# Token-mixer stages placed at half steps of the feed-forward products by a table

**Profiler page.** The page is one execution under the profiler, slowest core; times in us unless marked ns, Lnnn a source line. Parts: engine busy times, 40 slices in busy tenths (PEclk is TensorE's granted clock), DMA queues, the critical chain, the costliest instruction groups (busy, mean ns, idle before and its releaser), DMA issues.

```text
span 2815.8 us, 41626 instructions; the slowest of 8 cores (2783.8 to 2815.8 us)
## 1 busy us (share of the span) xinstructions
PE 2508.2 (89%) x13314; PEld 1182.5 (42%) x13314; DVE 1390.7 (49%) x2534; ACT 925.2 (33%) x1649; POOL 199.8 (7%) x292
## 2 busy tenths in 40 slices
PE   4999838995899898899999899899899899899999
PEld 2444314442344444444444444444444444444444
DVE  4653326523347447447357357357357357243343
ACT  2212201121243443443444444344434433312221
POOL 1001100000100100100000000000000000100000
PEclk9999969998999999999999999999999999999999
DMA  9799986429977687675573573573563654666563
GB/s 268 190 222 220 227 163 217 169 79 215 239 237 200 173 243 193 179 243 170 173 255 129 174 252 125 182 242 129 179 234 131 209 190 143 192 217 238 180 205 124
DMA packets 136209, 545.72 MB, mean 194 GB/s; under 512 B 16416, under 2 KB 18720, under 8 KB 123424
## 3 DMA queue, kind: packets, MB, share of 16 engines
q1 hardware_dynamic: 129328, 499.45, 53.9%
q0 software_dynamic: 6096, 43.52, 10.9%
q10 hardware_dynamic: 576, 0.09, 0.0%
HBM read 517.83 MB, written 94.90 MB: 218 GB/s over the span
## 4 chain that ended last, share of the span: by engine, by line
PE 60%; DVE 14%; DMA 11%; issue 7%; ACT 3%; another core or an unknown queue 2%; POOL 1%; SPq 1%; DVEq 1%; ACTq 0%; POOLq 0%
PE psum_all L518 15%; PE psum_all L487 14%; PE psum_all L495 14%; DMA xre<-x 5%; PE psum_all L547 3%; DMA x2s<-lnf 3%; PE psum_all L540 3%; DVE Sf L1144 3%; PE psum_all L634 2%; PE psum_all L556 2%; PE psum_all L442 1%; POOL ost L1400 1%; PE psum_all L558 1%; DVE xn L986 1%
## 5 line engine op out<-in xcount | busy, mean ns | idle before, releaser
L487 PE MATMUL psum_all<-hF,fw 128*128 128x512 bf16 x2288 | 565.8, 390 | 111.2 <-DVE tg L1035 89.2
L495 PE MATMUL psum_all<-hF,fw 128*128 128x512 bf16 x2288 | 547.6, 383 | 0.0
L518 PE MATMUL psum_all<-fw,act 128*128 128x512 bf16 x2288 | 527.8, 386 | 6.5 <-DMA fw<-w_ffn 5.0
L813 ACT ACTIVATE tg<-psum_all 128x512 f32<-128x512 f32 x352 | 209.6, 596 | 772.7 <-PE psum_all L487 750.7
L1035 DVE SCALAR_TENSOR_TENSOR tg<-tg,psum_all 128x512 f32<-128x512 f32 x352 | 240.6, 683 | 281.9 <-ACT tg L813 281.1
L487 PEld LDWEIGHTS psum_all<-hF,fw 128*128 128x128 bf16 x2288 | 218.4, 100 | 374.4 <-issue 160.6
L495 PEld LDWEIGHTS psum_all<-hF,fw 128*128 128x128 bf16 x2288 | 226.1, 99 | 277.9 <-issue 14.3
L518 PEld LDWEIGHTS psum_all<-fw,act 128*128 128x128 bf16 x2288 | 224.9, 99 | 279.1 <-issue 29.8
L1041 DVE SCALAR_TENSOR_TENSOR act<-tg,psum_all 128x512 bf16<-128x512 f32 x352 | 241.3, 685 | 83.3 <-PE psum_all L495 71.7
L1170 DVE TENSOR_TENSOR lnf<-psum_all,G 128x1024 f32<-128x1024 f32 x32 | 39.2, 1224 | 246.2 <-ACT lnf L909 246.2
L634 PE MATMUL psum_all<-mw,catT 128*128 128x512 bf16 x512 | 120.6, 390 | 21.8 <-DVE lnf L1170 21.7
(11 more groups left out here) (155 smaller groups left out, 2413.5 us busy)
## 6 DMA issues: line engine op xcount, KB each, us to landing
fw<-wf_s SPq DMA_DIRECT2D x320, 512.0 KB, 4.8
mw<-wm_s SPq DMA_DIRECT2D x56, 1024.0 KB, 7.2
fwe<-wf_s SPq DMA_DIRECT2D x96, 512.0 KB, 4.2
stg<-w_cond SPq DMA_DIRECT2D x36, 1024.0 KB, 10.5
xre<-x SPq DMA_DIRECT2D x36, 512.0 KB, 9.1
wf_s<-w_ffn POOLq DMA_DIRECT2D x17, 1024.0 KB, 12.2
xin<-x2s SPq DMA_DIRECT2D x34, 512.0 KB, 5.0
fw<-w_ffn POOLq DMA_DIRECT2D x32, 512.0 KB, 12.3
```

The source lines that it names most:

```text
L487: mt = P.matmul(bank(b), lhsT=w3[:, kk, 0:128], rhs=h[:, kk, :], start=(kk == 0), stop=(kk == 7))
L495: mt = P.matmul(bank(b + 1), lhsT=w3[:, kk, 128:256], rhs=h[:, kk, :], start=(kk == 0), stop=(kk == 7))
L518: mt = P.matmul(bank(tt), lhsT=acts[i][:, f, tt * 128:(tt + 1) * 128], rhs=wt[:, (f - f0) * 512:(f - f0 + 1) * 512], start=(f == 0), stop= ...
L813: A.activation(out=tg[(gi - 1) % 2][:], in_=bank(2 * (p % 2)), func=AF.Tanh, scale=0.5).then_inc(s_tanh, 1)
```

**Starting point.**

| what | us |
|---|---|
| median of 3 runs | 2821.77 (2820.34 to 2821.88) |
| the profiled execution, its own time | 2816.87 |
| its span, slowest core (core 1) | 2815.8 |
| spans of the 8 cores | 2783.8 to 2815.8 |
| PE busy in that span | 2508.2 (89%) |
| DVE, ACT, POOL busy | 1390.7, 925.2, 199.8 |

**Task.**

```
mod = silu(c) @ w_cond + b_cond                    # 9 vectors: sh, sc, gt for three sub-layers
h = rmsnorm(x) * (1 + sc1) + sh1
x = x + 0.5 * gt1 * rmsnorm((silu(h @ Wg1) * (h @ Wu1)) @ Wo1)       # inner width 2816
h = rmsnorm(x) * (1 + sc2) + sh2
aq, ak, av, hq, hf, hi, hg = split(h @ w_mix_in)
attn = sliding-window attention, 64-token chunks, own chunk and two before, rotary q and k, sinks
f = lb + (1 - lb) * sigmoid(hf);  k = 1 - f;  state = f * state + k * hi;  rec = rmsnorm(q . state) * silu(hg)
x = x + gt2 * rmsnorm(concat(attn, rec) @ w_mix_out)
h = rmsnorm(x) * (1 + sc3) + sh3
x = x + 0.5 * gt3 * rmsnorm((silu(h @ Wg2) * (h @ Wu2)) @ Wo2)
```

**Modification.** It replaces the hand-written slices by tables. A job now has 68 *half steps* h: 44 in the gate phase (behind the gate matmuls, 2f, and behind the up matmuls, 2f+1) and 24 in the out phase (each half chunk). `PE_AT`, `ACT_AT` and `DVE_AT` give each mixer stage a first half step and a distance: 11 half steps from tile to tile in the gate phase (10 before), 2 in the out phase. `gate_up` is split into `gate` and `up`, and `out_chunk` into halves, with `behind` after each on PE, `before` on ACT and DVE, `roots` on POOL. `state` on DVE stands at half step 9 of its tile, where it stood at the tenth; `mask`, `k2_make` and the others move likewise.

Four buffers `om` take the place of two; two of them lie over `cat`. ACT's square of the mixer's output writes into `qt` instead of `om`, with no wait for a store. The norm's transposes stand at half steps 44 to 46 and 57 to 59. `cat_T` and `mix_out` stand at half steps 48 to 55 (chunks 2 to 5), where they stood at chunks 0 to 4. G of a block uses banks Y0 and Y1 only, and its fourth tile moves into the next job (h = 1), with the second half of its `g_gate` on DVE at h = 1 and 3.

The residuals of a one-block job move from steps 0, 1, 3, 4 to 1, 7, 12, 18, those of a two-block job from 0 to 7 to 1, 4, 6, 9, 11, 14, 16, 19. The weight casts of jobs 2 to 5 move to steps listed in `CASTS`; the mixer's weight casts in job 1 keep their place. The conditioning sums of job 1 are spread over its whole length. The last tile of the second block's norm in job 1 (square, eps, norm) moves behind the first step's tanh. SP's loads of `xin`, of the mixer's residual and its stores move by one to three steps.

```diff
-        (5, [(1, "g", 2), (1, "g", 3), (1, "g", 4), (1, "g", 5)], (1, "g", 6), (1, "g", 7)),
-        (7, [(1, "g", 8), (1, "g", 9), (1, "g", 10), (1, "g", 11)], (1, "g", 12), (1, "g", 13)),
...
+        (5, [(1, "g", 4), (1, "g", 6), (1, "g", 8), (1, "g", 10)], (1, "g", 11), (1, "g", 12)),
+        (7, [(1, "g", 13), (1, "g", 15), (1, "g", 17), (1, "g", 19)], (1, "g", 20), (1, "g", 21)),
+        (6, [(1, "o", 0), (1, "o", 3), (1, "o", 6), (1, "o", 9)], (1, "o", 10), (1, "o", 11)),
+        (8, [(1, "o", 12), (1, "o", 15), (1, "o", 18), (1, "o", 21)], (1, "o", 22), (1, "o", 23))):
...
-RES_AT = {1: (0, 1, 3, 4), 2: (0, 1, 2, 3, 4, 5, 6, 7)}
+PE_AT = dict(qk=(0, 11), qkT=(3, 11), sc=(4, 11), pv=(6, 11), feat=(6, 11), k2T=(7, 11), st=(8, 11), rs=(9, 11), ro=(12, 11),
+             cat=(48, 2), mo=(49, 2), F=(50, 2))
+PE_NORM = {44: ("M", (0, 1)), 45: ("M", (2,)), 46: ("M", (3,)), 57: ("F", (0,)), 58: ("F", (1,)), 59: ("F", (2, 3))}
+PE_V = {60: 0, 61: 1, 62: 2, 63: 3}
+PE_G = {64: 0, 65: 1, 67: 2}
+ACT_AT = dict(vb=(1, 11), qc=(4, 11), ee=(3, 11), ex=(5, 11), yt=(7, 11), k2=(8, 11), sb0=(8, 11), sb=(11, 11), sq=(13, 11),
+              xsq=(5, 9), cc=(49, 2), ysq=(50, 2), ft=(51, 2))
+DVE_AT = dict(rope=(1, 11), an=(7, 11), qtl=(8, 11), dec=(5, 11), k2=(6, 11), state=(9, 11), scan=(10, 11), mask=(10, 11), rsum=(13, 11), rcat=(14, 11),
+              xeps=(6, 9), xn=(7, 9), forget=(52, 2), ms=(51, 2), mr=(53, 2))
...
+CASTS = {2: (14, 24, 29), 3: (4, 11, 18, 25, 30), 4: (4, 11, 18, 25, 30), 5: (4, 11, 18, 25)}
+WHEN = {}
+for _at, _tab in (("pe", PE_AT), ("act", ACT_AT), ("dve", DVE_AT)):
+    for _name, (_first, _dist) in _tab.items():
+        for _t in range(4):
+            WHEN[_at, _name, _first + _dist * _t] = _t
+
+RES_AT = {1: (1, 7, 12, 18), 2: (1, 4, 6, 9, 11, 14, 16, 19)}
...
-        om = [lb[:, 2 * i:2 * i + 2, :].rearrange("p a t -> p (a t)") for i in range(2)]
+        om = [at("om0", [128, D], F32, cat_off)[:], lb[:, 0:2, :].rearrange("p a t -> p (a t)"),
+              lb[:, 2:4, :].rearrange("p a t -> p (a t)"), at("om3", [128, D], F32, cat_off + 4096)[:]]
...
+            def behind(j, h):
+                m, mn = mixer_of(j), next_mixer(j)
+                if m is not None:
+                    T0 = 4 * m
+                    if h == 1:
+                        P.wait_ge(s_gu, T0 + 2)
+                        tokn(Y0, m, "G", 3, s_pg)
+                    t = WHEN.get(("pe", "ro", h))
+                    if t is not None:
+                        rec_out(T0 + t)
+                    t = WHEN.get(("pe", "qk", h))
+                    if t is not None:
+                        if t:
+                            P.wait_ge(s_st, 8 * (T0 + t))
+                        else:
+                            P.wait_ge(s_vc, T0 + 4)
+                        qk_proj(m, t)
...
-                    gate_up(j, f, i, p)
+                    gate(j, f, i, p)
+                    if i == NBK[j] - 1:
+                        behind(j, 2 * f)
+                    up(j, f, i, p)
...
-                        slice_g(j, f)
+                        behind(j, 2 * f + 1)
...
-                    if k > 3:
-                        A.wait_ge(X2S[T - 2][0], X2S[T - 2][1])
-                    A.activation(out=om[T % 2], in_=bank(X0, 2), func=AF.Square, accum_out=yst(T)[:, 0:1]).then_inc(s_ysq, 1)
...
+                        A.activation(out=qt[:].rearrange("p a t -> p (a t)"), in_=bank(X0, 2), func=AF.Square,
+                                     accum_out=yst(T0 + t)[:, 0:1]).then_inc(s_ysq, 1)
...
-                    if NBK[j] == 2 and j and p == 0:
+                        before(j, 2 * f)
+                    if NBK[j] == 2 and j and p == 1:
                         x_norm(NQ["F", j, 1], 3)
                     silu(j, f, i, p)
+                    if NBK[j] == 2 and j and p == 0:
+                        x_eps(NQ["F", j, 1], 3)
                     if i == NBK[j] - 1:
-                        mid_g(j, f)
+                        before(j, 2 * f + 1)
                     ffn_act(j, f, i, p)
                     if i == NBK[j] - 1:
-                        post_g(j, f)
+                        residuals(j, f)
+                        setup(j, f)
...
-                        if k in (4, 5):
-                            load_mres(m, k - 2)
-                        if 4 <= k <= 7:
-                            store_mres(4 * m + k - 4)
+                        if k in (6, 7):
+                            load_mres(m, k - 4)
+                        if 5 <= k <= 8:
+                            store_mres(4 * m + k - 5)
```

More of the change, by code:

```diff
@@ new lines, in behind @@
+                    if t is not None:
+                        if t:
+                            P.wait_ge(s_cc, T0 + t)
+                        else:
+                            P.wait_ge(s_cat2, 4 * (T0 + 4))
+                        cat_T(T0 + t)
+                    t = WHEN.get(("pe", "mo", h))
+                    if t is not None:
+                        if t:
+                            P.wait_ge(s_ym, T0 + t)
+                        elif mn is not None:
+                            P.wait_ge(s_hev, hev(NQ["M", mn], 7))
+                        else:
+                            P.wait_ge(s_st, 8 * (T0 + 4))
+                        mix_out(T0 + t)
@@ new lines, in behind @@
+                if mn is not None:
+                    T0 = 4 * mn
+                    t = WHEN.get(("pe", "F", h))
+                    if t is not None:
+                        if t:
+                            P.wait_ge(s_ft, T0 + t)
+                        else:
+                            P.wait_ge(s_hev, hev(NQ["M", mn], 7))
+                        feat(Y0, mn, "F", t, s_pf)
+                kind, d2s = PE_NORM.get(h, (None, None))
+                if kind == "M" and mn is not None:
@@ L845, in pre_g @@
                         A.activation(out=xx[:], in_=lb[:, t, :], func=AF.Exp, scale=-1.0).then_inc(s_xx, 1)
-                    elif r == 3 and t < 4:
+                    t = WHEN.get(("act", "qc", h))
+                    if t is not None:
+                        T = T0 + t
+                        A.wait_ge(s_qT, T + 1)
+                        A.activation(out=qkT[T % 3][:], in_=bank16(X0)[:, 0:640], func=AF.Copy).then_inc(s_qc, 1)
+                    t = WHEN.get(("act", "ex", h))
+                    if t is not None:
+                        T = T0 + t
                         for kb in ((0, 1) if T else (1,)):
@@ new lines, in before @@
+                kind, d0, d1 = ACT_H.get(h, (None, 0, 0))
+                if kind == "M" and mn is not None:
+                    h_move(NQ["M", mn], range(d0, d1), hM, 1)
+                elif kind == "F" and j < LAST:
+                    h_move(NQ["F", j + 1, 0], range(d0, d1), hF, 0 if JOBS[j + 1][0] == 0 else 2)
+                if h in FSQ and j < LAST:
+                    x_square(NQ["F", j + 1, 0], FSQ[h])
+                if j < LAST and NBK[j + 1] == 2 and h in (60, 62, 64):
+                    x_square(NQ["F", j + 1, 1], (h - 60) // 2)
@@ L1287, in post_g, with residuals @@
+                if mn is not None and h in DVE_G:
+                    g_gate(4 * mn + DVE_G[h])
+            def residuals(j, f):
                 if j and f in RES_AT[NBK[j - 1]]:
@@ L1694, in sp @@
                 SP.wait_ge(d_ob[k].h, 16 * d_ob[k].n)
-            for k in range(2):
+            for k in range(4):
                 SP.wait_ge(d_om[k].h, 16 * d_om[k].n)
```

570 lines of the change are left out of this document (305 added, 265 removed), and 2 rows, old and new, of the table MOD_FIN.

**Effect.** Faster: a run takes 6.7% less time than it did.

The changed kernel is faster: 0.933 of the time before, 95% interval 0.927 to 0.940, that is about 2633 us (single times 2621 to 2646) against 2822. Executions in which all cores of a die ran at a lower mean clock, two of the changed kernel's six (about 0.82) and some of the kernel before, are left out of every figure here. The forecast was 2575 with a range of 2515 to 2695: right in direction and inside the range, but the time is 58 us longer, and outside the likeliest case's own range (2515 to 2625).

What follows compares the result with a forecast made beforehand. PE was taken as the bound, losing time to waits for a late DVE and to the lower clock. From 2815.8, 152 (jobs 3 to 10), 57 (job 1) and 34 (job 2) gave 2572.8; stated 2575, range 2515 to 2695.

Steps and rivals of the forecast that it cites:

- the likeliest case: Whole kernel: the change works as summed, 2575 us with its own range 2515 to 2625; chance 0.58.
- The clock term: Jobs 3 to 10: of at most 49 us lost on PE to the lower clock, 37 taken as coming back.
- the term of the waits kept: Jobs 3 to 10: 24 us of PE's waits stay, 3 a job, with bounds 0 and 80.
- 2 us to spare: Out phase of jobs 3 to 10: G's third projection, behind residual, store and logarithm, still has 2 us to spare.
- The wait then has 2 us of slack: Gate phase of jobs 3 to 10: PE's wait for state gets 2 us of slack where 1.26 were missing.
- The 9.6 us ahead of job 1 go: Before job 1: 9.6 us of waits vanish, as the ACT square waiting for a late xin stands behind the first tanh.
- The 14 us of clock: Job 1: PE's time lost to the lower clock, 17 us at most, 14 taken as coming back.
- B: Rival: transfers decide; job 1 keeps its 45 us, job 2 its 30, the out phase its 80; 2666 us; chance 0.10.
- A: Rival, gate phase: DVE becomes the bound, a tile takes 28.5 us against 26.9; 2645 us; chance 0.17.
- C: Rival, mixer jobs: the chain through state stays as long and waits only move to other lines; 2684 us; chance 0.08.
- D: Rival: PE, dense on all eight cores, gets less clock; each tenth of its work at 1.2 GHz costs 242 us; chance 0.04.
- the 20 us more that the rule would have given: Job 1: with a chunk beside the casts taking about twice its time, no stall remains, 20 us more gain; not adopted.

Runs made afterwards that it cites:

- The run with the residuals ahead: Changed kernel with the mixer's residual loads of tiles 2 and 3 and stores of tiles 0 and 1 ahead of V, G and Q on SP: 0.919.
- the two runs that spend half a step each: Changed kernel with tiles 10 half steps apart instead of 11: 0.944 of the kernel before; changed kernel with state at half step 10 instead of 9: 0.952.
- the repeated run: The changed kernel run once more without any edit: 0.930 of the kernel before, 2612 to 2618 us.
- the two edits together: Changed kernel with job 1's casts one at a time and the mixer's residual loads ahead of V, G and Q on SP: 0.912, 2563 to 2569 us, once 2592.

**Why the prediction was right, and where it missed.**

**Jobs 3 to 10, 152 forecast, 134 measured.** The clock term was right: PE's busy time fell from 1502.3 to 1464.2, 38 us for 37. The idle time fell from 138.9 to 42.8; 24 were to be kept, so the term of the waits kept is the one mis-sized, by 19. The place was named: SP's order holds the residuals, the store, the logarithm and with it G, "2 us to spare". The measured 18.3 us are that chain. The prediction took 5 us for each residual behind the mixer's weights; in job 4 DVE waited 16.27 and 14.12. The run with the residuals ahead took 27 us off these jobs on core 6: 9.9 of the 18.3, 5.0 of the waits for ACT's out squares, 3.8 of those for weight chunks; the rest, some 9, is not traced to a line (the granted clock is 1.00 there, 0.99 here).

**The slack of the state chain** was right in its result and wrong in its working. "The wait then has 2 us of slack" counted two gains, the eleventh half step and `state` standing half a step earlier. But the start of `state` is tied to PE's own step through tanh and `silu`, and the table also moved `qk_proj` half a step earlier, from behind the up matmuls (half step 1) to behind the gate's (half step 0). From `state` to the next `qk_proj` only one half step was won. Slack is 0.6 us, and the two runs that spend half a step each get the whole wait back: that one was enough was in part luck.

**The out phase**: the four buffers did what was worked out, some 50 us by the run with two; 47 was the sum of the two waits in the earlier trace rows.

**Job 1, 57 forecast, 21 measured.** Of the mechanism all came: the stall moved to weight chunks, 21.7 us where 20 were kept, and the run with one cast at a time shows the casts as its cause. Two steps failed. "The 9.6 us ahead of job 1 go": they did not, a wait of 6.03 for a weight chunk stands in their place, and job 0 is 4.9 longer ahead of it (the other runs built on the changed kernel had 6.4 to 9.2 there, one of them for DVE's `obb` as before). Still, the idle time of the job came out near its term, 30.6 us for the 28 kept; the miss is in the clock. The 14 us of clock were to come back, while PE's busy time rose from 254.8 to 273.8. By the repeated run the stretch at 0.81 makes 26 of these 33 us; it was in no row of the trace before. The repeated run, without it, stands about 40 us over the forecast instead of 58: 18 in the mixer jobs, most of the rest in jobs 0 to 2.

**Job 2, 34 forecast, 29 measured**: 14.8 us of waits kept for 12. But the cause was half wrong: the casts' place decides (180 to 186 us with the old cast steps and the residuals spread), and the residuals' place does nothing more (156 to 159 with the old residual steps and the casts late).

**The rivals.** The likeliest case's range ended at 2625, though its terms at their upper bounds give B's 2666; the 2633 measured lie above the one and below the other. A did not come: PE's waits for `silu` and `ffn_act` in jobs 3 to 10 are under 2 us, though A's 2645 is nearer to the measurement than the forecast: its time would have been right for a wrong reason. B came in part: transfers decide what is left in job 1 and in G's chain. C fell: the wait for state is at 1.2 us, though 0.6 us decide it. D came in a form that was not worked out: not a tenth of the work at 1.2 GHz, but one stretch of some 140 us at 0.81 on two cores. The Trainium skill, "TensorE: Matmul & The Clock Gate", Part 1, has a state of 13/16 (0.8125) for a die on which three cores run dense matmuls. The level agrees with the 0.81 of the windows; the condition does not in these profiles, as two cores of the die have it while the others run dense at 1.00, and in jobs 11 to 13 all eight run dense at 1.00.

The Trainium skill, "DMA: Bandwidth & Descriptors", section on queues, rings and completion order, says that a DMA engine takes turns between its queues packet by packet. By an estimate from it a chunk beside the casts would take about twice its time. Here a chunk took 8.4 us without casts, 24.1 with one at a time and 44.0 beside seven, so three and five times (the loads beside them differ too), and the rows decide: the 20 us more that the rule would have given in job 1 did not come.

**What to carry to other kernels.**

When a wait is removed by giving a chain more room, measure its slack from the instruction that opens it, and count the steps from there to the one that waits: here a new table moved both ends, and one half step was won where two were counted. A burst of large transfers is a stall that moves from consumer to consumer until the burst itself is spread: here one wait per cast gave 22 to 31 us (0.922 against 0.930 and 0.933; the profile behind 0.933 shows the stretch at 0.81). In a queue that issues in the order written, as SP's here, put small transfers that somebody waits for ahead of prefetches that nobody needs yet: that was worth 27 us in the mixer jobs.

**What was not expected of the hardware.**

A granted clock of 0.81, constant over some 120 us in which PE was never idle, on a pair of cores (6 and 7 twice, 2 and 3 once) while the other six had 1.00. It came each time in job 1, in three of the ten profiles of kernels that issue job 1's casts together (the kernel before among them), and in none of the three that spread them, which are too few to tell. In the first profile it begins between the weight waits, not behind them: on cores 6 and 7 alike the windows show 0.81 already from 391 to 394 us, ahead of the wait that ends at 404.36. That it follows from the waits is not shown: the kernel before stands 44 us there and has 0.98 to 1.00 behind it, the repeated run has waits of 29.0 us there and the one with two om buffers 33.1, without it, and an execution of the two edits together took 2592 instead of 2567, with cores 2 and 3 at a mean clock of 0.978; no trace shows that one. What sets it off stays open.
